# The tail of a decoder layer: blocks in pairs, a norm's factor moved past a product, the residual kept in SBUF

### What is the reference?

```python
x = x + _rmsnorm(merged @ w_out, g_post_mix)                      # x1
h2 = _rmsnorm(x, g_pre_ffn)
f = (silu(h2 @ w_gate) * (h2 @ w_up)) @ w_down                    # 2048 -> 5632 -> 2048
x = x + _rmsnorm(f, g_post_ffn)                                   # x2
x = x + sigmoid(x @ w_ple_gate) * (p @ w_ple)                     # y
# _rmsnorm(x, g) = x * rsqrt(mean(x * x) + 1e-6) * g
# beside it: C_new = decay * C + k^T (wk * v), 64 states of 256 x 512 in each core
```

### What was edited?

- Output projection: the 16 blocks of a chunk go as 8 pairs. Evacuation, square, residual, sums of squares and the DMAs of a pair are one instruction each, over 128x2x368; the sums go from GpSimd to VectorE. The sum of a pair's two halves is folded at the end of a chunk.
- Second norm: `h2T` is now x1 times g only, made by ScalarE as soon as x1 is there. The row factor `rs2` multiplies both products of gate/up as they leave PSUM (two more VectorE operations for each block and chunk).
- x1 is stored through ScalarE's DMA queue, f too.
- Gate/up: 4 weight buffers in place of 5, 3 state buffers in place of 2; the first 12 steps go chunk by chunk.
- x2: `x1s` is read into `x2v`, a view of those parts of the activations `actT` that the down projection has finished with, and stays there. `x2s` is neither written nor read. f is read through 6 buffers in place of 3.
- Last stage: the first 18 steps go chunk by chunk, the norm of the last chunk is spread over steps 1 to 9, and PSUM is used in 3 pairs of banks in place of 4.

```diff
-        def mm2(c, b):
+        def mm2(c, q):
             t0, n = CH[c]
-            pb = bank(b % 4, n)
-            for kc in range(16):
-                S.mm(pb, wot[b][:, kc, :], mgT[:, kc, t0:t0 + n], kc == 0, kc == 15)
+            bb = (0, 2, 6)[mmp[0] % 3]
+            mmp[0] += 1
+            for j in range(2):
+                for kc in range(16):
+                    S.mm(bank(bb + j, n), wot[2 * q + j][:, kc, :], mgT[:, kc, t0:t0 + n], kc == 0, kc == 15)
+                yield
...
-                sq = sq_next()[:, 0:n]
-                S.act(sq, pb, AF.Square)
-                S.tt("pool", a1, a1, sq, ALU.add)
-            S.copy("act", slot[(c * 16 + b) % NSL][:, 0:n], pb)
+                sq = sq_next()[:, :, 0:n]
+                S.act(sq, pv, AF.Square)
+                S.tt("dve", a1, a1, sq, ALU.add)
+            S.copy("act", yp_[(c * 8 + q) % NYP][:, :, 0:n], pv)
...
+        def post2_pair(c, q):
...
+            for j in range(2):
+                S.stt("dve", y[:, j, :], y[:, j, :], g1T[:, 2 * q + j:2 * q + j + 1], rs1[:, 0:n], ALU.mult, ALU.mult)
+            S.tt("dve", y, y, xv, ALU.add)
+            if q + 2 < 8:
+                xtl(c, q + 2)
+            post2_acc(c)
...
+                S.act(sq, y, AF.Square)
+                pend.append(sq)
+            S.dma("act", dpair(x1s, c, q), y)
+            for j in range(2):
+                o, i_, g = h2T[:, 2 * q + j, t0:t0 + n], y[:, j, :], g2T[:, 2 * q + j:2 * q + j + 1]
+                S.add("act", lambda e_, o=o, i_=i_, g=g: e_.mul(o, i_, g), w=[o], r=[i_, g])
+
+        def post2_acc(c):
+            if pend:
+                a2 = acc2[:, :, 0:CH[c][1]]
+                S.tt("dve", a2, a2, pend.pop(), ALU.add)
...
-            row_rsqrt(rs2, acc2, n, bank(5))
-            yield
-            for b in range(16):
-                S.stt("dve", h2T[:, b, t0:t0 + n], sl(b), g2T[:, b:b + 1], rs2[:, 0:n], ALU.mult, ALU.mult)
...
         for c in range(3):
-            for b in range(16):
-                next(posts, None)
-                mm2(c, b)
...
-            run(posts)
-            posts = post2(c)
+            for q in range(8):
+                g = mm2(c, q)
+                if c > 0:
+                    if q == 0:
+                        post2_a(c - 1)
+                        next(g)
+                        post2_b(c - 1, 4)
+                    else:
+                        if q == 1 and c > 1:
+                            post2_c(c - 2, 5)
+                        post2_pair(c - 1, q - 1)
+                        next(g)
+                        if q == 7:
+                            post2_pair(c - 1, 7)
+                run(g)
...
-            sl_ = sil[it % 2][:, 0:n]
-            S.act(sl_, pg, AF.Silu)
-            S.tt("dve", actT[fc][:, t0:t0 + n], sl_, pu, ALU.mult)
...
+            s_, u_, r_ = sil[it % 2][:, 0:n], usc[:, 0:n], rs2[c][:, 0:n]
+            S.tt("dve", s_, pg, r_, ALU.mult)
+            S.act(s_, s_, AF.Silu)
+            S.tt("dve", u_, pu, r_, ALU.mult)
+            S.tt("dve", actT[fc][:, t0:t0 + n], s_, u_, ALU.mult)
+            if it < 7:
+                post2_pair(2, it)
...
-        def post5(c):
-            t0, n = CH[c]
-            for b in range(3):
-                ld5(c, b)
-            yield
-            row_rsqrt(rs3, acc3[c], n, bank(6))
-            yield
-            for b in range(16):
-                f_, x_ = fr5[(c * 16 + b) % 3][:, 0:n], xr5[(c * 16 + b) % 3][:, 0:n]
-                S.stt("dve", f_, f_, g3T[:, b:b + 1], rs3[:, 0:n], ALU.mult, ALU.mult)
-                S.tt("dve", x_, x_, f_, ALU.add)
-                S.copy("act", x2T[:, b, t0:t0 + n], x_)
-                S.dma("sp", x2s[c * 16 + b][:, 0:n], x_)
-                if b + 3 < 16:
-                    ld5(c, b + 3)
...
+        def post5_a(c):
+            n = CH[c][1]
+            for b in range(6):
+                fl5(c, b)
+            for b in range(16):
+                S.dma("sp", x2v(c, b), two(x1s[c * 16 + b][:, 0:n]))
...
+        def post5(c, b):
             t0, n = CH[c]
+            f_, x_ = fr5[b % 6][:, 0:n], x2v(c, b)
+            S.stt("dve", f_, f_, g3T[:, b:b + 1], rs3[:, 0:n], ALU.mult, ALU.mult)
+            S.tt("dve", x_, x_, two(f_), ALU.add)
+            if b + 6 < 16:
+                fl5(c, b + 6)
+            S.copy("act", two(x2T[:, b, t0:t0 + n]), x_)
...
-        for b in range(6):
-            xl5(b, 0)
-            xl5(b, 1)
         for it, (b, c) in enumerate(seq):
-            if it < 12:
-                next(posts, None)
-                if it == 11:
-                    run(posts)
-                    for k in range(6):
-                        xl5(k, 2)
             main5(it, b, c)
+            if it == 1:
+                post5_b(2)
+            if 2 <= it < 10:
+                post5(2, 2 * it - 4)
+                post5(2, 2 * it - 3)
```

More of the change, by code:

```diff
@@ L1272, in build, with pairv @@
             wol(b)
-        lo_units = [o_R1 + i * UNIT for i in range((o_R2 - o_R1) // UNIT)]
-        more = [a_sg + 4096, a_sg + 4096 + UNIT, a_w1 + 12288, o_samp_end + 12288]
-        units = lo_units + more
+        NYP = 11
+        pr_at = [o_R1 + i * 2 * UNIT for i in range((o_R2 - o_R1) // (2 * UNIT))]
+        assert len(pr_at) >= NYP + 6
         def unit(a):
             return A.view(a, [128, 368], F32)
[L1282 to L1289, removed]
+        def pairv(a):
+            return A.view(a, [128, 2, 368], F32)
+        yp_ = [pairv(a) for a in pr_at[0:NYP]]
+        xp_ = [pairv(a) for a in pr_at[NYP:NYP + 2]]
+        acc1, acc2 = pairv(pr_at[NYP + 2]), pairv(pr_at[NYP + 3])
+        sqp = [pairv(a) for a in pr_at[NYP + 4:NYP + 6]]
+        rs1 = unit(o_samp_end + 12288)
+        rs2 = [unit(a) for a in (a_w1 + 12288, a_sg + 4096, a_sg + 4096 + UNIT)]
         h2T = A.view(o_R1 - 2 * 16 * (HALO + T), [128, 16, T], BF16)
@@ L1294, in sq_next @@
             nsq[0] += 1
[L1295 removed]
+            return sqp[nsq[0] % 2]
         def row_rsqrt(dst, acc, n, pb):
[L1298 removed]
+            S.mm(pb[:, 0:n], onesF, acc, True, True)
             S.ts("dve", dst[:, 0:n], pb[:, 0:n], 1.0 / DM, EPS, ALU.mult, ALU.add)
@@ L1353, in build, with xtl @@
-        posts = iter(())
-        for c in range(3):
-            for b in range(16):
-                next(posts, None)
-                mm2(c, b)
-                if c == 2 and b % 2 == 1 and b < 8:
-                    w2(A.view(a_wo + (b // 2) * 8192, [128, 4096], BF16), wgu_t[b // 2])
-            run(posts)
-            posts = post2(c)
+            return d[c * 16 + 2 * q:c * 16 + 2 * q + 2].rearrange("a p n -> p a n")[:, :, 0:n]
+        def xtl(c, q):
+            S.dma("sp", xp_[q % 2][:, :, 0:CH[c][1]], dpair(xT_in, c, q))
@@ new lines, in post2_acc, with post2_a, post2_b, post2_c @@
+        def post2_acc(c):
+            if pend:
+                a2 = acc2[:, :, 0:CH[c][1]]
+                S.tt("dve", a2, a2, pend.pop(), ALU.add)
+        def post2_a(c):
+            xtl(c, 0)
+            xtl(c, 1)
+            fold(acc1, CH[c][1])
+            if c > 0:
+                post2_acc(c - 1)
+                fold(acc2, CH[c - 1][1])
+        def post2_b(c, pb):
+            n = CH[c][1]
+            row_rsqrt(rs1, acc1[:, 0, 0:n], n, bank(pb))
+        def post2_c(c, pb):
+            n = CH[c][1]
+            row_rsqrt(rs2[c], acc2[:, 0, 0:n], n, bank(pb))
@@ new lines, in build @@
+        for c in range(3):
+            for q in range(8):
+                g = mm2(c, q)
+                if c > 0:
+                    if q == 0:
+                        post2_a(c - 1)
+                        next(g)
+                        post2_b(c - 1, 4)
+                    else:
+                        if q == 1 and c > 1:
[5 more added lines that the diff above has]
+                run(g)
+                if c == 2 and q < 4:
+                    w2(A.view(a_wo + q * 8192, [128, 4096], BF16), wgu_t[q])
@@ L1364, in build @@
         act_at = [o_R2 + i * 2176 for i in range(16)] + [o_R1 + i * 2176 for i in range(24)] \
-            + [a_w1 + 13824 + i * 2176 for i in range(4)]
+            + [a_w1 + i * 2176 for i in range(4)]
         actT = [A.view(a, [128, T], BF16) for a in act_at]
[L1367 to L1370, removed]
@@ L1371, in build @@
-        kwm = [A.view(a_s + 2 * UNIT + i * 512, [64, 256], BF16) for i in range(2)]
-        wkm4 = A.view(a_s + 2 * UNIT + 1024, [64, 4, 16], F32)
-        assert 13824 + 4 * 2176 <= a_wo - a_w1
+        NW = 4
+        wgu = [A.view(a_wo + i * 8192, [128, 32, 128], BF16) for i in range(NW)]
+        a_s = a_w1 + 8704
+        sil = [unit(a_s + i * UNIT) for i in range(2)]
+        wkm4 = A.view(a_s + 2 * UNIT, [64, 4, 16], F32)
+        a_c3 = a_w1 + 12288 + UNIT
+        a_k = a_sg + 4096 + 2 * UNIT
@@ L1374, in build @@
+        kwm = [A.view(a, [64, 256], BF16) for a in (a_c3 + 4096, a_k, a_k + 512)]
```

(144 more changed lines are left out.)

55 lines of the change are left out of this document (21 added, 34 removed).

### What did one profiled run look like?

The page is one execution under the profiler, slowest core; times in us unless marked ns, Lnnn a source line. Parts: engine busy times, 40 slices in busy tenths (PEclk is TensorE's granted clock), DMA queues, the critical chain, the costliest instruction groups (busy, mean ns, idle before and its releaser), DMA issues.

```text
span 2669.3 us, 51016 instructions; the slowest of 8 cores (2638.2 to 2669.3 us)
## 1 busy us (share of the span) xinstructions
PE 2414.4 (90%) x18175; PEld 1489.9 (56%) x18175; DVE 786.3 (29%) x1513; ACT 508.8 (19%) x949; POOL 324.6 (12%) x497
## 2 busy tenths in 40 slices
PE   3999999999899999998769999999989999984389
PEld 3756874785454444455445555555555666652245
DVE  2552136126551121114552222222222000022434
ACT  4321024114231111114331000000000111111211
POOL 1000115114310000005430000000000000000000
PEclk9999999999899999999889999999999999996689
DMA  8232704772854455644555777777785544546676
GB/s 210 96 58 35 117 18 72 120 121 33 145 98 69 78 95 84 105 68 101 133 128 101 155 171 190 178 183 174 188 180 157 105 95 93 109 115 177 209 172 188
DMA packets 137452, 328.62 MB, mean 123 GB/s; under 512 B 14258, under 2 KB 80818, under 8 KB 123826
## 3 DMA queue, kind: packets, MB, share of 16 engines
q0 software_dynamic: 40144, 163.66, 37.5%
q1 hardware_dynamic: 97058, 161.71, 19.3%
HBM read 416.55 MB, written 72.42 MB: 183 GB/s over the span
## 4 chain that ended last, share of the span: by engine, by line
PE 80%; DMA 12%; DVE 3%; issue 2%; ACT 1%; SPq 1%; POOL 1%; DVEq 0%; ACTq 0%; POOLq 0%
PE ps L138 79%; DMA x2s<-big 4%; DMA CS<-big 2%; DMA big<-sC 2%; DVE big L183 2%; DMA big<-xT 1%; DMA big<-x 1%; DVE big L162 1%; PE ps L142 1%; SPq L135 1%; DMA big<-x1s 1%; DMA big<-wu_t 1%; POOL big L162 0%; ACT big L159 0%; DMA big<-wq_t 0%
## 5 line engine op out<-in xcount | busy, mean ns | idle before, releaser
L138 PE MATMUL ps<-big 128*128 128x368 bf16 (+8 forms) x17696 | 2392.5, 296 | 196.4 <-DVE big L162 107.7
L138 PEld LDWEIGHTS ps<-big 128*128 128x128 bf16 (+2 forms) x17696 | 1459.3, 99 | 1108.2 <-issue 286.5
L159 ACT ACTIVATE big<-ps 128x368 f32<-128x368 f32 (+4 forms) x411 | 196.3, 478 | 1128.6 <-PE ps L138 1103.8
L162 DVE TENSOR_TENSOR big<-big,ps 128x368 bf16<-128x368 f32 (+6 forms) x284 | 147.8, 522 | 835.4 <-PE ps L138 767.2
L162 DVE TENSOR_TENSOR big<-big 128x368 f32<-128x368 f32 (+13 forms) x362 | 192.4, 532 | 398.2 <-ACT big L159 285.1
L162 POOL TENSOR_TENSOR big<-big 128x1 f32<-128x1 f32 (+5 forms) x207 | 172.7, 839 | 207.5 <-ACT big L159 188.1
L183 DVE SCALAR_TENSOR_TENSOR big<-big,ps 128x1024 f32<-128x1024 f32 (+1 forms) x128 | 129.3, 1010 | 101.3 <-PE ps L138 60.4
L183 DVE SCALAR_TENSOR_TENSOR big<-big 128x368 f32<-128x368 f32 (+5 forms) x160 | 112.5, 725 | 48.6 <-DMA big<-fsc 41.2
L159 ACT ACTIVATE big<-big 128x368 f32<-128x368 f32 (+7 forms) x110 | 72.6, 661 | 161.9 <-DVE big L162 117.6
L135 POOL DMA_DIRECT2D big<-wgu_t x44 | 23.5, 534 | 587.1 <-PE ps L138 568.3
L187 ACT COPY big<-ps 128x368 f32<-128x368 f32 (+2 forms) x100 | 45.7, 457 | 251.8 <-PE ps L138 247.6
(11 more groups left out here) (37 smaller groups left out, 280.0 us busy)
## 6 DMA issues: line engine op xcount, KB each, us to landing
big<-wgu_t POOLq DMA_DIRECT2D x44, 1024.0 KB, 11.0
big<-sC SPq DMA_DIRECT2D x64, 512.0 KB, 5.4
CS<-big SPq DMA_DIRECT2D x64, 512.0 KB, 7.2
big<-wmg_t POOLq DMA_DIRECT2D x16, 1792.0 KB, 15.0
big<-wdn_t POOLq DMA_DIRECT2D x16, 1408.0 KB, 11.2
big<-x SPq DMA_DIRECT2D x16, 1024.0 KB, 6.5
big<-sC POOLq DMA_DIRECT2D x64, 256.0 KB, 6.1
big<-wpg_t POOLq DMA_DIRECT2D x16, 576.0 KB, 9.0
```

What stands on the lines that cost most here:

```text
L138: return self.add("pe", lambda e: e.matmul(out, lhsT, rhs, start=start, stop=stop, **kw), w=[out], r=[lhsT, rhs])
L159: return self.add(eng, lambda e: e.activation(out, in_, func, **kw), w=w, r=r)
L162: return self.add(eng, lambda e: e.tensor_tensor(out, in0, in1, op), w=[out], r=[in0, in1])
```

### How fast was the old version?

| | before |
|---|---|
| median of 3 executions | 2731.56 us |
| lowest and highest | 2680.68 and 2770.17 us |
| profiled execution | 2670.8 us |
| its span on the slowest core (core 6) | 2669.3 us |
| TensorE busy | 2414.4 us (90%) |
| VectorE busy | 786.3 us (29%) |
| ScalarE busy | 508.8 us (19%) |
| GpSimd busy | 324.6 us (12%) |
| granted TensorE clock, mean on core 6 | 0.958 |

### What did the forecast say?

TensorE was taken to bound the kernel, idle or at a lowered clock where the change acts. Gains of 46 and 103 us, less 5 for weight buffers, gave 144 off the median 2731.56: 2588 us, range 2530 to 2645.

### Did it help?

The kernel now needs 3.9% less time.

The changed kernel takes 0.961 of the time of the kernel before, 95% interval 0.957 to 0.965. The two executions compared took 2568.06 and 2577.19 us, the four of the kernel before 2668.54 to 2680.68 us (mean 2676.4), so the change is worth 0.039 x 2676 = 104 us. In the other executions of both kernels, the first median of 2731.56 us among them, the cores of one die ran at a lower TensorE clock and took longer; they are left out of every comparison, and the trace after is read on core 5, which is on the die that ran undisturbed in the profiled execution.

A forecast was written before the change was run, and what follows sets the result against it.

The forecast's parts named there:

- The tail's term: Norm and begin of the last stage, 2350 to 2560 us: of 123 us lost, 20 stay and 103 are won.
- the first stretch's term: Output projection, 1235 to 1450 us: of 66 us lost, 20 stay at the chunk ends and 46 are won.

### Why was the prediction right on the direction and near on the time, and wrong on where the gain comes from?

**The direction and the main cause were right.** The kernel became 104 us faster (ratio 0.961, interval 0.957 to 0.965). The main cause is the pass over a chunk that forms x2 after the down projection, and in it the store of x2 to DRAM: three buffers went through read of x1, add, store and again read, so the SyncE queue waited for one store to land per block, 3.0 to 3.6 us apart, 46 to 54 us for 16 blocks beside 27 us of matmuls, and the next chunk's norm matmul waited 38.5 and 41.3 us. The kernel before with that store left out (and x1 read in place of x2 as the last residual) took 0.9798 of the time, 54 us less. The changed kernel with the store put back where no buffer waits for it took about 10 us more by its time, and 7 more for TensorE's work from its 16000th matmul to its last, the 18175th. So it is the store's place in the ring that cost, about half of the whole gain (40 to 67 of 104 us), and not its 9 MB.

**The tail's term was nearly right in size.** It was put at 103 us won, with 20 us left of a loss of 123. With the new first stretch and the old tail together the kernel won only 17 us (10 to 24), which leaves some 87 us to the tail; from TensorE's 16000th matmul to its last the tail went from 456 to 378 us, 78 won. 43 us of loss stayed there. The prediction named the three buffers, the reads and the store together and did not weigh them. The 20 to 35 us of the tail that the store doesn't explain lie in the deeper buffers, the residual that is no longer read back and the last pass spread over the steps; they were not taken apart, so their shares stay open.

**The step that failed is the first stretch's term.** The prediction gave it 46 us, with 20 us left of a loss of 66. Alone it was worth 17 us or less (from TensorE's 9900th matmul to its 11500th 308 us became 294, and 292 in the changed kernel), and in the changed kernel 43 us of loss stayed. The prediction took TensorE's 40.8 us of waiting for GpSimd's sums as a wait that the change ends, and held that VectorE "just keeps up", since 4.4 us of its work stand against 4.9 us of matmuls per pair. Both readings were wrong. In the kernel before, the chain into the first of these waits went for 42% of its time through VectorE's scalings and the chain into the second for 73% through reads of x, GpSimd's adds being 10% and 2%. With the sums put back on GpSimd the changed kernel took 0.9597 against 0.961, no difference, and GpSimd was idle for 90.6 us for want of ScalarE's squares. And VectorE's busy time is not its pace: it waits for a square that ScalarE does behind scalings that wait for VectorE. A pair took 6.5 us, of which VectorE was busy 3.7, by the trace of the changed kernel (start, length, engine, operation):

```profile
1323.97 1.76 DVE L162 TENSOR_TENSOR big<-big 128x736 f32<-128x736 f32 x2
1325.82 0.82 ACT L159 ACTIVATE big<-big 128x736 f32<-128x736 f32 x1 [3.15 <-DVE big L162]
1326.55 1.08 ACT L1355 ACTIVATE big<-big 128x368 bf16<-128x368 f32 x2
1327.53 0.76 ACT L159 ACTIVATE big<-ps 128x736 f32<-128x736 f32 x1
1328.40 0.92 DVE L162 TENSOR_TENSOR big<-big 128x736 f32<-128x736 f32 x1 [2.67 <-ACT big L159]
1329.24 1.11 DVE L183 SCALAR_TENSOR_TENSOR big<-big 128x368 f32<-128x368 f32 x2
1330.45 1.76 DVE L162 TENSOR_TENSOR big<-big 128x736 f32<-128x736 f32 x2
```

From one pair's residual and sum at 1323.97 to the next one's at 1330.45 each engine stands still for about 3 us in turn: ScalarE 3.15 us for VectorE, VectorE 2.67 us for ScalarE. By an estimate from these, eight pairs at 6.5 in place of 4.9 us put a chunk's pass 13 us behind the matmuls beside it, and the first two norm waits are 9.5 and 13.3 us. With VectorE's add moved behind the next pair's residual, and in the last stage ScalarE's copy behind the next sigmoid, the same operations took about 16 us less (ratio 0.9551, with intervals that overlap; 14 us in the first stretch and 8 in the tail between the same matmuls), and the waits at the norm matmuls of the first stretch fell from 27.7 to 12.8 us. Which part of the change won the 16 us of the first stretch, the pass that went, VectorE freed from GpSimd's adds or the reads, was not taken apart. By the Trainium skill (PSUM — Partial Sum Buffer, Engine vs sequencer instructions) the queues of ScalarE and VectorE are strict first in, first out; the trace agrees, in that ScalarE's square at 1327.53, whose matmuls had ended by 1321.5, comes only after the two scalings at 1326.55.

**What holds the rest of the tail was half foreseen.** The prediction counted 18 us of VectorE and 30 us of reads for the last chunk against eighteen to thirty us of matmuls. The reads came due one chunk earlier as well: the space for x1 comes free only with a chunk's last down projection, the pass of the second chunk waited 18.6 us for x1, and the last norm matmul stood behind it for 20.3 us. Without the reads of x1 that wait was 10.45 us and the kernel about 12 us faster. The seven steps of 4.6 us in the last stage, 1.6 us of each a wait, were not foreseen. They are a ring of the same kind: VectorE's add of x2, ScalarE's copy of it, ScalarE's sigmoid behind the copy, and VectorE's product that empties the PSUM bank for TensorE.

**Gate/up was a gain, not a cost.** The prediction set aside 5 us of loss for four weight buffers in place of five. It was not needed: from 1450 to 2200 us of the changed kernel TensorE has no wait that the trace shows and is busy all the time. In the kernel before it did wait there, on the slowest core, 1450 to 2300 us:

```profile
PE ps L138 <- DVE big L176: 11.2, 2, 6.9
```

That is VectorE's operand for the state updates, behind reads of the states through two buffers, for which VectorE waited 38.9 us. The changed kernel has three. From TensorE's 11500th matmul to its 16000th, mostly gate/up, the time went from 715 us in the median (729 on the slowest core, 712 on the fastest) to 712 on every core. The prediction had no term for this; no run has the third buffer alone, so that it is the cause is likely and not shown.

**The nearness of the time is luck.** The 2588 us were reached by taking 144 us off a median of 2731.56 us, 55 us above the 2676.4 us of the executions compared. The gain of 144 us was 40 too large and the base 55 too high, and the two errors cancel but for 15 us against 2568 and 2577 us. Taken off 2670.8, the profiled execution's time, the same sum would have given 2527 us.

### What carries over to other kernels?

Where few buffers cycle through a read, an operation and a store on one DMA queue, count landings per block, not bytes alone: if that pace is slower than the matmuls beside it, keep the value on chip or take the store out of the ring. When two in-order engines feed each other, their busy shares say nothing of the pace; follow one block around both engines and add the waits, and issue first what already has its inputs (the sigmoid, the next residual) and then what waits for the other engine. An engine that the waits name as releaser may itself have been idle for want of input, so read its idle time and the chain behind it before moving its work away. Where two whole times differ by less than their scatter, compare the time between the same matmuls on several cores.

### What did the runs show of the hardware that was not expected?

One double-width add is cheaper than two single ones: VectorE's fp32 add of 368 elements took 542 ns and that of 736 elements 924 ns, not 1084. The Trainium skill (VectorE: DVE Perf Modes, the TRN2 errata on SBUF sources) gives (N + 151)/0.96 ns for such an add, measured there at 512 and 2048 elements; by an estimate from it these two take 541 and 924 ns, and the trace agrees. The prediction had priced each double add at 1.08 us.

GpSimd's adds slow VectorE down. VectorE's scaling of 368 elements (1190 to 1450 us) took these times in the kernel before, with GpSimd adding; in the changed kernel, without it; and in the changed kernel with the sums back on GpSimd:

```profile
L183 DVE SCALAR_TENSOR_TENSOR big<-big 128x368 f32<-128x368 f32 x32 | 27.4, 858 | 1.3 <-ACT big L159 1.3
```

```profile
L183 DVE SCALAR_TENSOR_TENSOR big<-big 128x368 f32<-128x368 f32 x32 | 17.7, 596 | 0.0
```

```profile
L183 DVE SCALAR_TENSOR_TENSOR big<-big 128x368 f32<-128x368 f32 x32 | 20.7, 686 | 0.0
```

The Trainium skill (SBUF — State Buffer, SBUF: two separate sides) says that VectorE with two SBUF inputs and a GpSimd instruction that reads SBUF share a port pair that one of them holds for a whole instruction; 858 and 686 ns against 596 agree with that. In the changed kernel it made no difference to the time (0.9597 against 0.961). In the kernel before it may have: VectorE's scalings of 352 elements, 1031 ns each from 1240 to 1272 us where the changed kernel needs 580, are the largest part of the chain into the first norm wait. What that cost alone was not measured.
